# Identity products become transposes, and two products lose columns, in the gated-delta stage of a hybrid decoder step

**Trace summary.** How to read it: one execution, slowest core, us unless ns; L and a number is a source line. 1 busy time by engine, 2 the same in 40 slices (tenths; PEclk the granted TensorE clock), 3 DMA queues, 4 the chain that set the end, 5 groups by cost and what they waited for, 6 DMA issues and landing times. The chain is left out here.

```text
span 4478.2 us, 52241 instructions
## 1 busy us (share of the span) xinstructions
PE 3913.8 (87%) x19882; PEld 3191.5 (71%) x19882; DVE 2178.8 (49%) x4270; ACT 1549.6 (35%) x2446; POOL 653.2 (15%) x530
## 2 busy tenths in 40 slices
PE   7778887898859877888888887989999999979999
PEld 4445454455448556787777776889999999958787
DVE  5528988988953485333433333344444444420200
ACT  2115555665735323333333332132222222221211
POOL 0000000000000003222222220011111111124443
PEclk9889998999969678798998888999999999989999
DMA  2242221121142201110111004312121111154433
GB/s 93 73 113 69 56 60 49 53 64 34 47 143 84 63 9 46 42 35 27 44 36 30 22 9 158 114 40 57 38 57 38 51 43 46 39 179 150 127 119 108
DMA packets 286955, 298.53 MB, mean 67 GB/s; under 512 B 33711, under 2 KB 231215, under 8 KB 281738
## 3 DMA queue, kind: packets, MB, share of 16 engines
q1 hardware_dynamic: 271278, 256.80, 19.9%
q0 software_dynamic: 2112, 20.97, 1.2%
q10 hardware_dynamic: 13376, 18.25, 1.2%
HBM read 202.15 MB, written 94.10 MB: 66 GB/s over the span
## 5 line engine op out<-in xcount | busy, mean ns | idle before, releaser
L530 PE MATMUL chan_p_g<-ht,chan_w 128*128 128x412 f32 (+1 forms) x1760 | 676.5, 528 | 63.2 <-ACT chan_flat L578 34.1
L935 PE MATMUL up_p_g<-ht_high,up_wh 128*128 128x412 f32 (+1 forms) x1760 | 617.4, 351 | 0.1
L935 PE MATMUL up_p_g<-ht_low,up_wh 128*128 128x412 f32 (+1 forms) x1760 | 615.3, 350 | 0.0
L935 PE MATMUL up_p_g<-ht_high,up_wl 128*128 128x412 f32 (+1 forms) x1760 | 615.1, 350 | 0.0
L530 PEld LDWEIGHTS chan_p_g<-ht,chan_w 128*128 128x128 f32 x1760 | 341.9, 197 | 309.3 <-issue 229.2
L956 ACT ACTIVATE up_pre<-up_p_g 128x412 f32<-128x412 f32 (+1 forms) x220 | 113.2, 515 | 738.0 <-PE up_p_g L935 738.0
L1334 ACT ACTIVATE chan_signed<-chan_sc,chan_trial 128x512 bf16<-128x512 f32 (+6 forms) x224 | 304.9, 1361 | 148.5 <-DVE chan_trial L1389 127.8
L935 PEld LDWEIGHTS up_p_g<-ht_high,up_wh 128*128 128x128 f32 x1760 | 331.5, 188 | 1.7 <-POOL up_wl L992 0.5
L935 PEld LDWEIGHTS up_p_g<-ht_low,up_wh 128*128 128x128 f32 x1760 | 331.4, 188 | 1.2
L935 PEld LDWEIGHTS up_p_g<-ht_high,up_wl 128*128 128x128 f32 x1760 | 331.1, 188 | 0.5
L1024 DVE TENSOR_SCALAR up_acc<-up_pre,up_taps 128x2048 f32<-128x2048 f32 x44 | 59.3, 1347 | 557.4 <-ACT up_pre L956 557.4
(11 more groups left out here) (557 smaller groups left out, 7127.5 us busy)
## 6 DMA issues: line engine op xcount, KB each, us to landing
down_a<-scratch_act SPq DMA_DIRECT2D x88, 512.0 KB, 3.7
scratch_act<-up_acc SPq DMA_DIRECT2D x22, 1028.0 KB, 5.2
up_w<-in_w_up SPq DMA_DIRECT2D x44, 512.0 KB, 6.4
chan_iq<-scratch_iq SPq DMA_DIRECT2D x28, 512.0 KB, 7.2
scratch_qkv<-chan_acc SPq DMA_DIRECT2D x12, 1028.0 KB, 4.6
mid_raw<-scratch_qkv SPq DMA_DIRECT2D x16, 768.0 KB, 5.4
chan_w<-in_w_in SPq DMA_DIRECT2D x22, 512.0 KB, 4.5
proj_x<-in_x_prompt SPq DMA_DIRECT2D x16, 512.0 KB, 3.6
```

The source lines that it names most:

```text
L530: last = pe.matmul(p_g[u % BANKS][:, 0:cols.stop - cols.start], weights[:, k, :], K.ht[:, k, cols], start=(k == 0), stop=(k == KD - 1))
L935: last = pe.matmul(p_g[u][:, 0:cols.stop - cols.start], wp[s][:, k, :], hp[:, k, cols], start=(k == 0 and m == 0), stop=(k == KD - 1 and m ...
```

**Old kernel.**

- time, median of 3 runs: 4464.32 us (4462.8 to 4479.46)
- profiled execution, its own time: 4479.46 us
- its span: 4478.2 us
- TensorE matmul busy: 3913.8 us (87%)
- TensorE weight load busy: 3191.5 us (71%)
- VectorE / ScalarE / GpSimd busy: 2178.8 / 1549.6 / 653.2 us
- mean granted TensorE clock: 0.914

**Reference program.**

```python
diff = gc[..., :, None] - gc[..., None, :]
decay = jnp.where(lower, jnp.exp(jnp.where(lower, diff, 0.0)), 0.0)
kb = k * beta[..., None]
a_mat = jnp.where(strict, jnp.einsum('bhnid,bhnjd->bhnij', kb, k) * decay, 0.0)
rhs = jnp.concatenate([v * beta[..., None], kb * jnp.exp(gc)[..., None]], axis=-1)
sol = lax.linalg.triangular_solve(a_mat + eye, rhs, left_side=True, lower=True, unit_diagonal=True)
...
def step(s, xs):
    q_c, k_c, u_c, w_c, qk_c, gl_c = xs
    v_new = u_c - jnp.einsum('bhck,bhkv->bhcv', w_c, s)
    o = jnp.einsum('bhck,bhkv->bhcv', q_c, s) + jnp.einsum('bhij,bhjv->bhiv', qk_c, v_new)
    s = s * gl_c[..., None, None] + jnp.einsum('bhck,bhcv->bhkv', k_c, v_new)
    return s, o
```

**Patch.** Five groups of products with the identity (k, v, the normalized k, the system, the output) are issued as transposes of the same tiles. The column sums use one column of ones in place of 64, and their eight results lie side by side. The level product `yv` computes only the 64 even columns of each head that ScalarE copies, and writes them packed into the lower half of the bank; ScalarE reads them there.

```diff
-    sums_in = staticmethod(lambda t: t[:, :, :].rearrange("p h n -> p (h n)").rearrange("p (i n) -> p i n", n=64))
...
-                    last = pe.matmul(self.sums_in(B[b])[:, i, :], self.kwd[b][:, i, :], K.ones[:, 0:64], start=True, stop=True)
+                    last = pe.matmul(B[b][:, 0, i:i + 1], self.kwd[b][:, i, :], K.ones[:, 0:1], start=True, stop=True)
...
-                    last = pe.matmul(B[b][:, h, :], self.raw[b][:, GH + h, :], K.ident[:, :], start=True, stop=True)
+                    last = pe.transpose(B[b][:, h, :], self.raw[b][:, GH + h, :], K.ident[:, :])
...
-                    last = pe.matmul(A[b][:, h, :], self.raw[b][:, 2 * GH + h, :], K.ident[:, :], start=True, stop=True)
+                    last = pe.transpose(A[b][:, h, :], self.raw[b][:, 2 * GH + h, :], K.ident[:, :])
...
-                    last = pe.matmul(B[b][:, h, :], self.kn[b][:, h, :], K.ident[:, :], start=True, stop=True)
+                    last = pe.transpose(B[b][:, h, :], self.kn[b][:, h, :], K.ident[:, :])
...
-                    last = pe.matmul(A[b][:, h, :], self.el[b][:, h, :], K.ident[:, :], start=True, stop=True)
+                    last = pe.transpose(A[b][:, h, :], self.el[b][:, h, :], K.ident[:, :])
...
-                        last = pe.matmul(A[b][:, h, :], self.atm[b][:, h, :], self.x[b][:, h, :], start=True, stop=True)
+                        last = pe.matmul(self.halves(self.low(A[b])[:, h * 64:h * 64 + 64], l), self.atm[b][:, h, :],
+                                         self.even(self.x[b][:, h, :], l), start=True, stop=True)
...
-                    last = pe.matmul(A[b][:, h, :], self.kn[b][:, h, :], K.ident[:, :], start=True, stop=True)
+                    last = pe.transpose(A[b][:, h, :], self.kn[b][:, h, :], K.ident[:, :])
...
-                    act.activation(self.evens(self.y[l % 2][b][:, :, :], l), self.evens(A[b][:, :, :], l), ACT.Copy).then_inc(S["ycopy"], 1)
+                    act.activation(self.evens(self.y[l % 2][b][:, :, :], l), self.halves(self.low(A[b]), l), ACT.Copy).then_inc(S["ycopy"], 1)
...
-                dve.tensor_scalar(st[:, b, 0:8], self.sums_in(B[b])[:, :, 0], EPS, None, ALU.add).then_inc(S["sums"], 1)
+                dve.tensor_scalar(st[:, b, 0:8], B[b][:, 0, 0:8], EPS, None, ALU.add).then_inc(S["sums"], 1)
```

**Effect.** Change in run time: +0.91%.

The changed kernel takes 4508.26 us (median of 4 runs, 4502.11 to 4510.86) against 4467.19 us for the kernel before (median of 4 runs, timed beside it): 1.0091 times the time before, 95% interval 1.0068 to 1.0113, so 41 us slower. The profiled execution of the changed kernel is long for it, 4541.99 us, and that of the kernel before stood 12 us above its own median; differences between traces are therefore read for their place, and their size is taken from the timed comparisons.

The account below looks back on a forecast made before the run. TensorE was taken as the nearest limit in the delta-rule stage, busy 730.7 of 860 us. Savings of 41, 8 and perhaps 2 us made a 51 us ceiling; half, about 27, gave 4464 - 27 = 4437 us, range 4415 to 4461.

Parts of the forecast that it names:

- the sum: Delta-rule stage: savings of 41, 8 and perhaps 2 us, counted at half, about 27 us, taken off 4464 us.
- The saving of the level product: Level loop: halved columns save 0.08 us a set, 8 us over 96 sets.
- The saving of a transpose per set: Five kinds of identity product as transposes: about 0.5 us a set of four heads, 41 us over 80 sets.
- half of the savings lies on the path: Delta-rule stage: output transposes and level loop gain, most other transposes stand ahead of waits; about 27 us counted.
- the reason forecast for a part of them: Transposes of k, v, normalized k and system: mostly ahead of ACT or DVE waits, where shorter products only lengthen the wait.
- more than 0.5 us a set: Two output transposes: on the path and at half pace (3.33 us for two sets), so each set saves more than 0.5 us.
- The sums, counted as a gain of 2 us: Column sums in the delta-rule stage: they keep their eight weight loads and save perhaps 2 us.
- The way to the other side: Delta-rule stage: less matmul work ahead of waits lowers TensorE's clock to 0.82, adding 50 us, ending near 4487; slower 0.08.
- the 51 us ceiling: Delta-rule stage: most the change could save, from transposes 41 us, level product 8 us and column sums perhaps 2 us.

**Why the prediction was wrong.**

The forecast was a gain of 27 us. The whole change took 4508.26 us against 4467.19, 41 us more, outside the range given (4415 to 4461). The main cause is the narrowing of the level product from 128 to 64 columns: it lowers TensorE's granted clock in the level loop. Alone it made the kernel 33 us slower (ratio 1.0074); and with the 128 columns put back in the otherwise complete change, the kernel stood at 1.0009 of the time before and the loop's clock at 0.850, against 0.853 before and 0.758 with the change.

- **The step that failed is that the sum left TensorE's clock as it was.** It took the removed work off at its own time and had no term for what the clock would do; the loss of clock stood beside it as a rival. In the level loop (the six levels of the inverse, over all eight pairs) that term was the largest of all: the loop grew from 411 to 454 us, with TensorE idle 33 and then 31 us in it. As the clock has two levels, 1.2 and 2.4 GHz, the means say how long the loop ran at the low one: about 121 us before (0.853 over 411 us) and 220 us after (0.758 over 454 us).
- **The saving of the level product, counted as 8 us, was mis-sized.** It was read from a 128-column and a 64-column group that differ in more than columns (0.94 and about 0.85 us). Measured on the same line at the full clock, two sets went from 1.78 to 1.73 us: 0.025 us a set, 2.4 us over 96 sets. Each product carries a weight load of the same 128x128 tile before and after, which probably sets the pace. So the work that was removed had cost next to nothing, and without it the clock was lower.
- **The saving of a transpose per set was right.** Four matmuls with the identity took about 0.9 us at the full clock; four transposes of the changed kernel take 0.43 us (2300.54 to 2300.97), like the transposes that were already there. 320 records went away.
- **That half of the savings lies on the path was wrong: for the transposes, none of it arrived.** The five transposes alone measured 1.0002 (0.9992 to 1.0012). For the four of the early part of a pair, from its sums to the system matrix (k, v, the normalized k, the system), the reason forecast for a part of them held: a shorter product only lengthens the wait behind it. With these four alone TensorE was busy 20.1 us less in the early part and idle 16.3 us more. For the output the reason is the clock. With the output transpose alone, the stretch from the output product to the next sums shrank from 39.0 to 31.3 us, and the early part of the next pairs grew from 280.6 to 287.3 us, with no more idle time. One turn between pairs, the one before the fifth pair, where 4.8 of these 6.7 us lie, shows it: behind a wait of 2.19 us for VectorE the clock falls to its low level; two output sets done in 1.51 us in place of 3.33 only leave the sums behind them to run at half pace, 3.30 us in place of 1.92, and the low stretch lasts 13.6 us in place of 3.4. What was counted as more than 0.5 us a set because the stretch ran slowly was a low clock, and shortening the work did not end it sooner.
- **The sums, counted as a gain of 2 us from no row, cost about 6** (ratio 1.0013, 1.0003 to 1.0023). Sixteen records take 1.74 us with 64 columns and 1.72 us with one. The separate ratios add up: 0.0002 + 0.0074 + 0.0013 = 0.0089, against 0.0091 measured for all, closer than their intervals would make one expect.
- **The way to the other side was named and held too unlikely.** The prediction put a clock of 0.82 over the whole delta-rule stage (1830 to 2690 us of the trace) at 4487 us and gave slower a chance of 0.08; the clock came to 0.78 in the traced execution. Its reason was less matmul work ahead of each wait. That fits this turn between pairs. The larger loss came in the level loop, and there the waits were the same: with the level product narrowed alone, the second pair's loop has the same two waits of about 2 us as before, and the clock falls at them in both kernels. With the narrower products behind the waits it stayed low for 27.3 us, against 13.6 us before.

One term is off by a slip: half of the 51 us ceiling is 25.5 us, not 27. It changes nothing in the outcome.

The Trainium skill, page "TensorE: Matmul & The Clock Gate", section "What's actually happening", says that the engine's clock is set by how busy it has been recently. The trace agrees that the clock moves with the work issued, but the busy time of the records doesn't tell it here: the fourth pair's level loop was busy 44.96 of 47.0 us at a clock of 0.85 before, and 59.49 of 61.6 us at 0.64 after.

What stays open: why the clock comes back later behind narrower or fewer products, whether the output transposes prolong the low clock as transposes or as shorter work, why some pairs keep it (the fifth pair's loop ran at 0.93 with the level product narrowed alone) while others lose it, and where the 0.18% that the four early transposes cost by themselves lies.

**What to carry to other kernels.**

Before counting a matmul's columns as time, compare the same line at two widths: 64 columns in place of 128 gave 0.025 us a set here. Where a stage runs below the full clock, do not book a saving of TensorE work until the granted clock of the stretches behind it is looked at: here the five transposes saved records and the kernel gained nothing (1.0002), in part because the clock stayed low for longer behind a wait and the next work ran at it. A change made of several edits should be timed edit by edit: here one gained nothing, one lost 6 us and one lost 33 us.

**What the hardware showed that was not expected.**

TensorE can be issued matmul after matmul with hardly a gap and still run at the low one of its two levels (1.2 of 2.4 GHz): in the changed kernel's fourth pair the level loop ran at 0.64 on average over 61.6 us with 59.49 us busy, eight records of 64 columns taking 1.71 us where they take 0.89 us at the full clock. In that loop the clock even fell once with no wait before it: the engine was busy for all of 2236 to 2245 us at 1.00 and for all of 2246 to 2262 us at 0.50. Putting back columns whose results nobody reads, in the otherwise complete change, restored this loop to 46.9 us at a clock of 0.85.
